# Longer runs for the weight loads and a new order of work in the first token tile of a fused decoder block

### What is the reference?

```python
mod = silu(c) @ w_ada + b_ada                    # six vectors of 1024 per sequence
sh1, sc1, g1, sh2, sc2, g2 = split(mod, 6)
h = layer_norm(x) * (1 + sc1) + sh1              # x: 4096 x 1024 per core, float32
a_val, a_gate, u_pool, gate_a, gate_b = split(h @ w_in)      # 512, 512, 512, 1024, 1024
ya = silu(layer_norm(causal_dwconv31(a_val * sigmoid(a_gate)))) @ w_pw_a
yb = einsum(causal_multiscale_pool(u_pool), w_pool) * pool_scale   # windows 2, 4, 8, 16
x = layer_norm(alpha * x + g1 * ((sigmoid(gate_a) * ya + sigmoid(gate_b) * yb) @ w_out))
h = layer_norm(x) * (1 + sc2) + sh2
v, gt = split(causal_dwconv3(h @ w_up))
x = layer_norm(alpha * x + g2 * ((gelu(gt) * v) @ w_down))
```

### What was edited?

Weight loads that were two DMAs of 512-element runs become one DMA each, over the whole contiguous row of a partition. GpSimd starts with w_ada only when the first 128 rows of x have landed. Tile 1's rows of x are asked for after gate 1 of tile 0, and the row of b_ada after tile 1's first normalisation. `load_in(8)` goes ahead of w_pw and w_pool, `load_in(9)` to `(13)` and the third part of w_ada directly behind them. On VectorE `pool_out(0, 2)` moves between the two halves of the convolution's normalisation, `pool_out(0, 3)` behind the first gate product, and the statistics of tile 1's rows from products 0 and 1 to 2 and 3. `transposes(1)` moves behind gate 7, and ScalarE's normalisation and modulation of tile 1 move accordingly.

```diff
@@ -183,10 +183,10 @@
 
 
     q_cols, q_ident, q_ln1, q_ln2 = sig("q_cols", 16), sig("q_ident", 16), sig("q_ln1", 32), sig("q_ln2", 32)
-    q_ada = [[sig("q_ada%d_%d" % (p, h), 32) for h in range(2 if p < 2 else 1)] for p in range(3)]
+    q_ada = [[sig("q_ada%d_%d" % (p, h), 16) for h in range(2 if p < 2 else 1)] for p in range(3)]
     q_rg = sig("q_rg", 16)
-    q_win = [sig("q_win%d" % m, 32) for m in range(14)]
-    q_wpw, q_wpool = sig("q_wpw", 32), sig("q_wpool", 16)
+    q_win = [sig("q_win%d" % m, 16) for m in range(14)]
+    q_wpw, q_wpool = sig("q_wpw", 16), sig("q_wpool", 16)
     q_cast = sig("q_cast", 16)
     q_xr = [sig("q_xr%d" % i, 16) for i in range(NSUB)]
     q_x2 = [sig("q_x2_%d" % i, 16) for i in range(2)]
@@ -350,10 +350,11 @@
                 if it == 1 and c > 0:
                     load_out_weight(3 + c)
             if it == 0:
+                e.wait_ge(*t_g.at(0, 3))
                 for s in range(NSUB):
                     load_front(1, s)
 
-                e.wait_ge(*t_g.at(0, 3))
+                e.wait_ge(*a_xn.at(1, 0))
                 e.dma_start(out=g1b[:, :], in_=brow_d.broadcast_to([P, D])).then_inc(q_brow.sem, 16)
                 for s in range(2):
                     load_third(s)
@@ -515,7 +516,7 @@
             return mm
 
         def mod_half(p, h, stage, b):
-            e.wait_ge(q_ada[p][h].sem, 32)
+            e.wait_ge(q_ada[p][h].sem, 16)
             for n in range(4):
                 mm = mod_chunk(stage[:, 4 * h + n], b, n)
             mm.then_inc(t_mod.sem, 1)
@@ -523,7 +524,7 @@
 
         def mod_rows(p, stage, pair):
 
-            e.wait_ge(q_ada[p][0].sem, 32)
+            e.wait_ge(q_ada[p][0].sem, 16)
             e.wait_ge(*v_rep.at(0, 0))
             for h in range(2):
                 e.wait_ge(*free[pair[h]])
@@ -591,7 +592,7 @@
             pair = gate_pair[j]
             for w in range(2):
                 if it == 0:
-                    e.wait_ge(q_win[6 + j].sem, 32)
+                    e.wait_ge(q_win[6 + j].sem, 16)
                 proj(it, 12 + 2 * j + w, pair[w]).then_inc(t_g.sem, 1)
                 free[pair[w]] = a_gate.at(it, 2 * j + w)
 
@@ -641,7 +642,7 @@
             for c in range(4):
                 pair = glu_pair[c]
                 if it == 0:
-                    e.wait_ge(q_win[c].sem, 32)
+                    e.wait_ge(q_win[c].sem, 16)
                 proj(it, 2 * c, pair[0], first=(c == 0)).then_inc(t_a1.sem, 1)
                 free[pair[0]] = v_glu.at(it, c)
                 proj(it, 2 * c + 1, pair[1]).then_inc(t_a1.sem, 1)
@@ -650,7 +651,7 @@
                     mod_rows(2, ada_a, C)
             for g in range(4):
                 if it == 0:
-                    e.wait_ge(q_win[4 + g // 2].sem, 32)
+                    e.wait_ge(q_win[4 + g // 2].sem, 16)
                 proj(it, 8 + g, pool_bank[g]).then_inc(t_p.sem, 1)
                 free[pool_bank[g]] = a_ub.at(it, g)
             if it > 0:
@@ -673,7 +674,7 @@
                 mix_out(it - 1, 3)
             gate(it, 2)
             if it == 0:
-                e.wait_ge(q_wpw.sem, 32)
+                e.wait_ge(q_wpw.sem, 16)
                 e.wait_ge(q_wpool.sem, 16)
             branches(it, 0)
             branches(it, 1)
@@ -685,9 +686,9 @@
             branches(it, 4)
             gate(it, 6)
             branches(it, 5)
+            gate(it, 7)
             if it == 0:
                 transposes(1)
-            gate(it, 7)
             if 1 <= it <= 6:
                 mod_quad(it - 1)
             branches(it, 6)
@@ -863,6 +864,8 @@
                     *t_a1.at(it, 2 * c + 1)).then_inc(a_sig.sem, 1)
                 if c > 0:
                     store_glu(it, c - 1)
+                if it == 1 and c == 0:
+                    rstd0(2, 0)
                 if it == 1 and c > 0 and c < 3:
                     normalise(2, c - 1)
             pool_in(it, 0)
@@ -905,16 +908,13 @@
                 rstd(a_ln1, it - 1, 0, lnt[:, 1, :], mv1[:, :, 1], rs1[:, :], v_ln1.at(it - 1, 11))
             for j in range(3, KC):
                 gates(it, j)
-                if it == 0 and j == 3:
-                    for h in range(2):
-                        rstd0(1, h)
-                if it == 0 and j == 4:
-                    for s in range(NSUB):
+                if it == 0 and j in (4, 5):
+                    for s in (2 * j - 8, 2 * j - 7):
                         normalise(1, s)
-                if it == 0 and j == 6:
+                if it == 0 and j in (3, 4):
+                    rstd0(1, j - 3)
+                if it == 0 and j == 7:
                     modulate(1)
-                if it == 0 and j == 7:
-                    rstd0(2, 0)
 
 
         norm_after = ((8, 10, 16, 18), (8, 10, 12, 14))
@@ -1155,6 +1155,8 @@
             for c in range(4):
                 e.tensor_tensor(out=yb[:, c, :], in0=yb[:, c, :], in1=ps[:, bank_mean, :], op=ALU.subtract).then_inc(
                     v_z.sem, 1)
+            if it == 0:
+                pool_out(it, 2)
             e.wait_ge(*a_ms.at(it, 2))
             for c in range(4):
                 e.tensor_tensor(out=yb[:, c, :], in0=yb[:, c, :], in1=nrm[1], op=ALU.mult)._wait_ge(
@@ -1164,20 +1166,17 @@
                 mix_res(it - 1, 3)
                 mix_norm(it - 1, 2)
                 mix_norm(it - 1, 3)
-            if it == 0:
-                pool_out(it, 2)
             for j in range(KC):
                 gate_products(it, j)
-                if it == 0 and j < 2:
-                    front_stats(1, 2 * j)
-                    front_stats(1, 2 * j + 1)
-                if it == 0 and j == 1:
+                if it == 0 and j == 0:
                     pool_out(it, 3)
-                if it == 0 and j == 3:
-                    for h in range(2):
-                        shift0(1, h)
-                if it == 0 and j in (5, 6):
-                    front_stats(2, j - 5)
+                if it == 0 and j in (3, 4):
+                    shift0(1, j - 3)
+                if it == 0 and j in (2, 3):
+                    front_stats(1, 2 * j - 4)
+                    front_stats(1, 2 * j - 3)
+                if it == 0 and j in (6, 7):
+                    front_stats(2, j - 6)
                 if it > 0 and j in (1, 3, 5, 7):
                     mix_apply(it - 1, j // 2)
                 if it > 0 and j in (2, 4, 6):
@@ -1255,15 +1254,10 @@
                     q_cast.sem, 16)
             cast[0] += count
 
-        def load_halves(out, src, q):
-
-            for h in range(2):
-                e.dma_start(out=out.rearrange("p n k c -> p n (k c)")[:, :, 512 * h:512 * h + 512],
-                            in_=src.rearrange("p (n x) -> p n x", x=D)[:, :, 512 * h:512 * h + 512]).then_inc(q.sem, 16)
-
         def load_ada(p, h, stage):
             n = 4 if p < 2 else KC
-            load_halves(stage[:, n * h:n * h + n, :, :], wada_d[:, p, n * h * D:(n * h + n) * D], q_ada[p][h])
+            e.dma_start(out=stage[:, n * h:n * h + n, :, :].rearrange("p n k c -> p (n k c)"),
+                        in_=wada_d[:, p, n * h * D:(n * h + n) * D]).then_inc(q_ada[p][h].sem, 16)
 
         def load_quad(m):
             p, n = 3 + m // 2, 4 * (m % 2)
@@ -1281,12 +1275,14 @@
                 "(c p) d -> p c d", p=P)).then_inc(q_dn[i].sem, 16)
 
         def load_in(m):
-            load_halves(win[:, 2 * m:2 * m + 2, :, :], win_d[:, 2 * m * D:(2 * m + 2) * D], q_win[m])
+            e.dma_start(out=win[:, 2 * m:2 * m + 2, :, :].rearrange("p n k c -> p (n k c)"),
+                        in_=win_d[:, 2 * m * D:(2 * m + 2) * D]).then_inc(q_win[m].sem, 16)
 
         e.memset(ones_f[:, :], 1.0 / 512.0).then_inc(p_set.sem, 1)
         e.memset(zeros[:, :, :], 0.0).then_inc(p_set.sem, 1)
         e.memset(eps_t[:, :], EPS).then_inc(p_set.sem, 1)
         e.memset(ub[:, :, 0:15], 0.0).then_inc(p_head.sem, 1)
+        e.wait_ge(q_xr[0].sem, 16)
         for h in range(2):
             load_ada(0, h, ada_a)
             load_ada(1, h, ada_b)
@@ -1315,15 +1311,13 @@
 
                     for c in range(4):
                         e.wait_ge(q_tap[c].sem, 64)
-                    load_halves(wpw[:, :, :].rearrange("p c (k d) -> p c k d", d=P), wpw_d, q_wpw)
+                    load_in(8)
+                    e.dma_start(out=wpw[:, :, :].rearrange("p c d -> p (c d)"), in_=wpw_d).then_inc(q_wpw.sem, 16)
                     e.dma_start(out=wpool[:, :], in_=wpool_d).then_inc(q_wpool.sem, 16)
-                    load_in(8)
-                if it == 0 and g == 2:
-                    for m in (9, 10, 11):
+                    for m in range(9, 14):
                         load_in(m)
-                if it == 0 and g == 3:
-                    for m in (12, 13):
-                        load_in(m)
+                    e.wait_ge(*t_mod.at(2, 0))
+                    load_ada(2, 0, ada_a)
                 if it == 0:
                     n = (2 << g) - 1
                     src = win2[g % 2]
```

(3 more changed lines are left out.)

### Where does the old version spend its time?

How to read it: one execution, slowest core, us unless ns; L and a number is a source line. 1 busy time by engine, 2 the same in 40 slices (tenths; PEclk the granted TensorE clock), 3 DMA queues, 4 the chain that set the end, 5 groups by cost and what they waited for, 6 DMA issues and landing times.

```text
span 1684.4 us, 24494 instructions; the slowest of 8 cores (1668.5 to 1684.4 us)
## 1 busy us (share of the span) xinstructions
PE 1594.7 (95%) x8528; PEld 731.8 (43%) x8528; DVE 1236.9 (73%) x1765; ACT 857.3 (51%) x1581; POOL 534.0 (32%) x757
## 2 busy tenths in 40 slices
PE   1768999999999999998999999999999999999997
PEld 1324444444444444443344444444444444444443
DVE  2143786868686876788969779698697796986986
ACT  2236637272828282724627537447265385373560
POOL 4042332323233323422304405224134053152340
PEclk9789999999999999999999999999999999999999
DMA  9995765857575857987532222112222222222101
GB/s 161 168 188 123 193 144 128 169 130 180 119 180 114 188 115 174 204 216 172 179 84 76 75 88 88 39 75 88 63 77 83 70 71 64 88 88 63 63 1 63
DMA packets 114874, 196.07 MB, mean 116 GB/s; under 512 B 39920, under 2 KB 74992, under 8 KB 113648
## 3 DMA queue, kind: packets, MB, share of 16 engines
q1 hardware_dynamic: 90256, 151.77, 30.9%
q0 software_dynamic: 19888, 38.54, 15.4%
q10 hardware_dynamic: 4608, 4.20, 0.8%
HBM read 180.53 MB, written 56.13 MB: 141 GB/s over the span
## 4 chain that ended last, share of the span: by engine, by line
PE 83%; DMA 7%; DVE 6%; ACT 1%; issue 1%; POOL 1%; SPq 1%; DVEq 0%; ACTq 0%; POOLq 0%
PE ps L710 32%; PE ps L564 21%; PE ps L724 18%; PE ps L626 5%; DMA sb_win<-win 4%; PE ps L603 3%; PE ps L575 3%; PE ps L552 1%; DVE sb_xr L996 1%; DMA sb_xr<-x 1%; DVE sb_sc L1198 1%; DVE sb_st L971 1%; DMA glu<-sb_glu 1%; DVE sb_yg L1198 1%; PE ps L612 1%
## 5 line engine op out<-in xcount | busy, mean ns | idle before, releaser
L710 PE MATMUL ps<-sb_hT,sb_wup 128*128 128x512 bf16 x2816 | 615.5, 381 | 11.6 <-DVE sb_sc L1198 10.7
L710 PEld LDWEIGHTS ps<-sb_hT,sb_wup 128*128 128x128 bf16 x2816 | 276.3, 98 | 349.3 <-DVE sb_sc L1198 13.6
L564 PE MATMUL ps<-sb_hT,sb_win 128*128 128x512 bf16 x1792 | 402.3, 383 | 19.6 <-DMA sb_win<-win 15.2
L724 PE MATMUL ps<-sb_wdn,sb_gT 128*128 128x512 bf16 x1408 | 305.4, 379 | 0.5 <-POOL sb_gT L1376 0.5
L564 PEld LDWEIGHTS ps<-sb_hT,sb_win 128*128 128x128 bf16 x1792 | 176.5, 99 | 236.4 <-issue 24.5
L1376 POOL TENSOR_TENSOR sb_gT<-sb_yg,sb_sc 128x512 bf16<-128x512 f32 x176 | 224.9, 1279 | 82.9 <-ACT sb_yg L934 81.6
L724 PEld LDWEIGHTS ps<-sb_wdn,sb_gT 128*128 128x128 bf16 x1408 | 137.6, 98 | 167.0 <-issue 1.0
L948 ACT ACTIVATE sb_yg<-ps,sb_cols 128x512 f32<-128x512 f32 x176 | 138.0, 784 | 67.0 <-PE ps L710 66.7
L1365 POOL TENSOR_TENSOR sb_mg<-sb_sc 128x512 bf16<-128x512 f32 x64 | 105.6, 1652 | 165.7 <-DVE sb_sc L1047 165.6
L948 ACT ACTIVATE sb_sc<-ps,sb_cols 128x512 f32<-128x512 f32 x176 | 136.3, 775 | 41.3 <-PE ps L710 34.2
L934 ACT ACTIVATE sb_yg<-sb_yg 128x512 f32<-128x512 f32 x176 | 111.3, 632 | 77.2 <-POOL sb_yg L1385 39.4
(11 more groups left out here) (109 smaller groups left out, 1560.1 us busy)
## 6 DMA issues: line engine op xcount, KB each, us to landing
sb_xr<-x SPq DMA_DIRECT2D x64, 512.0 KB, 5.9
sb_xs<-x SPq DMA_DIRECT2D x60, 512.0 KB, 4.2
sb_taps<-glu SPq DMA_DIRECT2D x128, 135.0 KB, 5.5
x<-sb_xr SPq DMA_DIRECT2D x32, 512.0 KB, 3.9
out<-sb_xs SPq DMA_DIRECT2D x31, 512.0 KB, 2.6
wsc<-wff POOLq DMA_DIRECT2D x21, 512.0 KB, 6.6
sb_win<-win POOLq DMA_DIRECT2D x28, 256.0 KB, 38.3
sb_wup<-wsc SPq DMA_DIRECT2D x14, 512.0 KB, 10.4
```

The lines of the kernel that those rows point to most:

```text
L564: mm = e.matmul(ps[:, b, :], lhsT=win[:, k, kc, :], rhs=hT[it % 2][:, kc, :], start=(kc == 0), stop=(kc == KC - 1))
L710: mm = e.matmul(ps[:, b, :], lhsT=wup[n][:, w, kc, :], rhs=hT[0][:, kc, :], start=(kc == 0), stop=(kc == KC - 1))
L724: mm = e.matmul(ps[:, b, :], lhsT=gT[:, n, s * P:(s + 1) * P], rhs=wdn[:, n, h * 512:(h + 1) * 512], start=(n == 0), stop=(n == NFF - 1))
```

### What were the times without the change?

| what | before |
|---|---|
| time, median of 3 runs | 1688.22 us |
| time of the profiled execution (slowest core) | 1685.99 us |
| span of the profiled execution, core 5 | 1684.4 us |
| spans of the 8 cores | 1668.5 to 1684.4 us |
| TensorE matmul busy | 1594.7 us (95%) |
| VectorE, ScalarE, GpSimd busy | 73%, 51%, 32% |
| TensorE's waits in the first 260 us: for w_ada | 40.7 us in 4 |
| for w_in | 15.2 us in 2, the longest 12.5 |
| for the convolution's taps | 7.2 us in 4 |

### Faster or slower?

The edit saved 0.76% of the run time.

The changed kernel takes 1675.09 us (median of 4 runs, 1674.73 to 1676.18) against 1689.39 us for the kernel before, run on the same chip. The ratio is 0.9924, with a 95% interval of 0.9907 to 0.9941. By the ratio that is 0.0076 x 1689.39 = 12.8 us less, and 10.0 to 15.7 us by its interval. In some executions, of the kernels of the experiments too, the cores of one die or of both ran at a lower clock and took some per cent longer; such executions are left out of all ratios and means.

The account below looks back on a forecast made before the run. Ahead of about 200 us the kernel was taken as bound by weight loads, after that by a TensorE busy nearly without a gap. The terms 3.5 + 9.5 + 3 - 3 = 13 us gave 1675 us, range 1667 to 1685 us.

Parts of the forecast that it names:

- A faster weight queue: Before the first projection: longer runs raise the rate of GpSimd's weight queue by some 10%, which gives 3 to 4 us.
- Letting x's first rows go ahead: At the start of the kernel: letting x's rows go first only swaps bytes in a full queue, about zero.
- about 9.5 us sooner: Branches of tile 0: third gate's weights there at 97 us, so branches wait only for zT and start about 9.5 us sooner.
- Another 3 us: Behind the branches' start: last pool output moved forward and statistics later shorten ScalarE's 13.53 us wait for GpSimd's merge; 3 us off.
- 3 us lost because the modulation of tile 1 is partly exposed: Before tile 1's first projection: modulation of tile 1 begins only after gate 7 and is partly exposed; costs some 3 us.
- What tile 0 saves should reach the end: From about 200 us on: TensorE is busy nearly without a gap, so tile 0's saving reaches the end; later loads hardly matter.

### Why was the prediction right, and where its steps were not?

The forecast was 1675 us and the kernel took 1675.09; the sum of 13 us stands against 12.8 us by the ratio (10.0 to 15.7). The size is right, but partly by errors that cancel and partly by luck: on a second chip the same change gave 0.9941, about 10 us, and the mean span of the eight cores fell by 10.3 us on the chip of the result and 10.8 us on the second.

The main cause of the gain is that the weights of tile 0 come in time. TensorE's wait for the third gate's weights, 12.48 us on the slowest core and 10.7 us in the mean of the eight, is gone, and the first projection starts 7.0 us sooner. The whole gain needs two things. The DMA queue that loads and casts the weights moves 157 GB/s with runs over a partition's whole row, and 134 GB/s with runs of 512 elements; and the third gate's weights stand ahead of w_pw and w_pool, with tile 1's rows out of their way. With the whole change but short runs the ratio to the kernel before was 0.9999 (0.9973 to 1.0024): TensorE then waited 11.56 us for w_pool in place of 12.5 us for the third gate. With long runs alone it was 0.9988 (0.9965 to 1.0010), and the third gate still waited 8.2 us. Long runs together with GpSimd's wait for x's first rows, in the old order, gave 0.9961 (0.9940 to 0.9982). The full change has 0.9924, and 0.9941 on the second chip. In the mean span of all cores, less noisy than the slowest, these four are 0.8, 5.7, 8.4 and, on the second chip, 10.8 us below the kernel before on the same chip (each within 2 to 3 us): long runs alone bring half, the new order with short runs nothing that can be seen. The wait for x's first rows was not tried with short runs in the old order.

Point by point:

- A faster weight queue, "some 10%, which gives 3 to 4 us" up to the first projection. The 10% came from no row. The rate rose by 17%, and the first projection came 7.0 us sooner in the mean of the cores (50.9 to 43.9 us); with short runs put back it was 6.7 us later than with long ones on the same chip (52.8 and 46.1 us). This term was too small by half. It is not the rate alone: without the wait for x's first rows half of it is gone again, as the next point says.
- Letting x's first rows go ahead, "about zero". For the time that held: without this wait the changed kernel had a ratio of 0.9920, with it 0.9941 on another chip, inside each other's intervals. The reason given, that it only swaps bytes in a full queue, was wrong. With long runs and without the wait the last of x's first rows was read at 36 to 37 us in place of 14 to 21, TensorE stood 15 us for them, and the first projection was 3.4 us later. The lead of the wait is lost again behind it, in the wait for the convolution's taps (7.1 us in the mean of the cores with it, 4.0 without). Why the taps then come no sooner stays open.
- The branches "about 9.5 us sooner" through the third gate's weights. Between the statistics and the first branch 9.2 us went away (17.2 to 8.0 us). With the old place of these weights and of tile 1's rows back in the changed kernel, the gate waited 6.7 us on the slowest core, and the branches came 6.7 us later in the mean, 5.0 of them behind the statistics; this rests on one execution. The limit named, the normalised convolution zT, is the one that the trace shows: TensorE waits 3.4 us for VectorE's part of it. The forecast did not see that w_pw and w_pool, moved behind, would become the wait if the queue stayed slow.
- "Another 3 us" from early pool outputs, and 3 us lost because the modulation of tile 1 is partly exposed. The gain came: ScalarE's wait for GpSimd's merge fell from 13.5 to at most 3.4 us, and TensorE's waits for ScalarE's gates from 4.1 to 0.7 us in the mean. The loss came from elsewhere: TensorE waited only 0.7 us for the modulated rows of tile 1, but from the first branch to the fourth gate it took 5.3 us where it took 2.2 before. This stretch ran at a granted clock of 0.50 behind the wait for zT, which the forecast did not price. So from the first branch to the gate row of tile 1 the kernel takes 40.2 us, and took 40.6 before: the two terms together are zero, as summed, by luck in the second. With the old order of tile 0 put back, this stretch took 46.1 us and the ratio was 0.9999, because tile 1's rows, asked for later, then stood in front of the last pool output. The new order guards the late rows; it is not a gain of its own.
- "What tile 0 saves should reach the end". This step failed. 15.5 us were gained up to tile 1's gate row, 13.5 us were left at the end of tile 1, and 10.3 us in the mean span of the cores. Of the 2.0 us lost in tile 1, TensorE's waits hold 1.3: 0.7 us for VectorE's work on the gate row and 1.0 for the taps, less 0.3 elsewhere. My explanation, that tile 2's rows come late, fell: with these rows asked for 16 us sooner TensorE waited 1.4 us less for the gate row and 1.3 us more for the taps, and the ratio did not move (0.9942 against 0.9941). What takes the other 3 us, behind tile 1, stays open, and it may be nothing: each side is one profiled execution, and the mean spans of single executions of one kernel scatter by 2 to 4 us (standard deviation).

The underestimated start (3.5 us too small) and the loss behind tile 0 (5 us, not forecast) about cancel; in the time of the slowest core, which fell by 12.8 us where the mean span fell by 10.3, the rest is chance.

### What carries over to other kernels?

When loads are reordered in a queue that is full, ask for each piece that moves back when it is needed: here the order paid nothing until the queue was faster, and the faster queue alone paid half of the gain in the mean of the cores and too little to be seen in the slowest. Undo each part alone and also try it alone, since the parts need not add up. Follow a gain through later milestones of all cores: a start 7 us earlier was 6 us at the statistics, and a lead of 3 us from one wait was gone 45 us later. Where the time of the slowest core is too noisy to tell two kernels apart, compare the mean span of all cores over all executions.

### What did the runs show of the hardware?

Two queues do not share the DMA engines by bytes asked. With w_ada and x's first 2 MB started together, the median landing of x's loads was 12.0 us while w_ada's packets were near 1 KB, and 21.0 to 22.5 us when they were about 5 KB (7.5 to 9.2 us when x's first load went alone). The Trainium skill, "DMA: Bandwidth & Descriptors", section "Queues, rings and completion order", says that an engine takes turns between queues by whole packets; by that rule larger packets in one queue take a larger share, and these traces agree with it.

The queue that casts gained 17% from longer rows (134 to 157 GB/s, counted in bytes written), while the plain queue beside it moved about 310 GB/s when x went alone (0.93 MB between 6 and 9 us in the changed kernel). And the low clock after a wait costs its own time. The rows by stretch (busy time and count of each engine, then granted clock, DMA share, GB/s) are of the kernel before and of the changed one:

```profile
90.00:97.70 7.70, 7.70 (x32) 3.31 (x30) 1.29 (x2) 2.71 (x5) 7.19 (x10) 1.00 1.09 153
101.00:104.00 3.00, 0.00 (x0) 0.00 (x0) 3.00 (x6) 2.75 (x4) 0.00 (x0) 0.50 1.00 158
110.20:112.00 1.80, 1.78 (x5) 0.69 (x6) 0.00 (x0) 0.00 (x0) 1.80 (x4) 0.50 1.10 319
97.70:115.60 17.90, 5.42 (x18) 2.10 (x18) 6.09 (x10) 9.33 (x11) 9.88 (x14) 0.62 1.10 201
```

```profile
98.50:103.70 5.20, 4.48 (x11) 1.37 (x12) 2.92 (x4) 4.06 (x6) 4.39 (x4) 0.50 1.04 217
```

In the kernel before, the granted clock fell from 1.00 to 0.50 within the wait of 12.5 us and was still 0.50 when the third gate began; over the wait and the gate together it was 0.62 in the mean, and the 16 matmuls of the gate took 5.41 us in place of 3.62. In the changed kernel the stretch right after the 3.4 us wait has 0.50 too, the lower of the two levels (1.2 GHz), so the shorter wait did not avoid it, and the first branches ran slow.
